# A mixture-of-experts router whose token blocks become the stationary operand of TensorE

**Trace summary.** The page is one execution under the profiler, slowest core; times in us unless marked ns, Lnnn a source line. Parts: engine busy times, 40 slices in busy tenths (PEclk is TensorE's granted clock), DMA queues, the critical chain, the costliest instruction groups (busy, mean ns, idle before and its releaser), DMA issues. The chain is left out here.

```text
span 2473.2 us, 29924 instructions
## 1 busy us (share of the span) xinstructions
PE 2398.3 (97%) x12122; PEld 2009.5 (81%) x12123; DVE 1351.6 (55%) x1524; ACT 1025.6 (41%) x1183; POOL 209.1 (8%) x188
## 2 busy tenths in 40 slices
PE   7999999999999999999988999999999999999995
PEld 7888888888778788888855888888888888888884
DVE  5353434444345455445466666666666666666674
ACT  4532222222135344343322455454545445454553
POOL 0000000000000000000001101111111100111223
PEclk9999999999999999999999999999999999999998
DMA  7652433342433336334034566666666666666795
GB/s 274 247 180 92 154 118 136 119 136 89 166 120 111 128 120 221 120 132 139 20 103 145 187 216 211 218 221 218 213 215 217 194 211 214 217 221 220 253 317 197
DMA packets 259970, 434.75 MB, mean 176 GB/s; under 512 B 8648, under 2 KB 139776, under 8 KB 259888
## 3 DMA queue, kind: packets, MB, share of 16 engines
q1 hardware_dynamic: 235392, 345.56, 41.5%
q0 software_dynamic: 23200, 87.41, 11.0%
q10 hardware_dynamic: 1296, 0.62, 0.1%
HBM read 373.65 MB, written 59.90 MB: 175 GB/s over the span
## 5 line engine op out<-in xcount | busy, mean ns | idle before, releaser
L90 DVE TENSOR_TENSOR w_lo<-w_raw,w_hi 128x2048 fp32r<-128x2048 f32 x300 | 687.3, 2292 | 613.3 <-ACT w_hi L85 609.2
L85 ACT ACTIVATE w_hi<-w_raw 128x2048 fp32r<-128x2048 f32 x300 | 574.6, 1915 | 669.9 <-PE ps L202 600.1
L1859 PE MATMUL ps<-act_hi,w_hi 128*128 128x512 f32 x1024 | 363.5, 400 | 2.9 <-DVE act_hi L1682 2.9
L1859 PE MATMUL ps<-act_lo,w_hi 128*128 128x512 f32 x1024 | 362.0, 399 | 0.0
L200 PE MATMUL ps<-w_hi,q_hi 128*128 128x512 f32 x800 | 315.0, 394 | 8.7 <-DVE vin L1697 6.7
L202 PE MATMUL ps<-w_hi,q_lo 128*128 128x512 f32 x800 | 312.4, 390 | 0.0
L201 PE MATMUL ps<-w_lo,q_hi 128*128 128x512 f32 x800 | 312.3, 390 | 0.0
L1860 PE MATMUL ps<-act_hi,w_lo 128*128 128x256 f32 x1024 | 288.2, 281 | 0.0
L1860 PE MATMUL ps<-act_lo,w_lo 128*128 128x256 f32 x1024 | 287.6, 281 | 0.0
L1859 PEld LDWEIGHTS ps<-act_hi,w_hi 128*128 128x128 f32 x1024 | 193.1, 189 | 51.3 <-issue 3.2
L1859 PEld LDWEIGHTS ps<-act_lo,w_hi 128*128 128x128 f32 x1024 | 192.4, 188 | 47.8
(11 more groups left out here) (260 smaller groups left out, 3094.3 us busy)
## 6 DMA issues: line engine op xcount, KB each, us to landing
w_raw<-in_moe_w_gate SPq DMA_DIRECT2D x64, 1024.0 KB, 5.3
w_raw<-in_moe_w_up SPq DMA_DIRECT2D x64, 1024.0 KB, 5.3
w_raw<-in_moe_w_down SPq DMA_DIRECT2D x64, 1024.0 KB, 5.1
w_raw<-in_conv_w_in SPq DMA_DIRECT2D x48, 1024.0 KB, 5.2
w_raw<-in_conv_w_out SPq DMA_DIRECT2D x16, 1024.0 KB, 11.3
w_raw<-query_by_keys SPq DMA_DIRECT2D x16, 1024.0 KB, 6.6
w_raw<-values_by_output SPq DMA_DIRECT2D x16, 1024.0 KB, 8.9
h<-in_x SPq DMA_DIRECT2D x6, 2048.0 KB, 9.3
```

Source lines behind the costliest of these rows:

```text
L85: act.activation(self.hi[split], self.raw[raw], ACT.Copy).then_inc(self.hi_done, 1)
L90: dve.tensor_tensor(self.lo[split], self.raw[raw], self.hi[split].bitcast(F32), ALU.subtract).then_inc(self.lo_vector, 1)
L1859: pe.matmul(o, hi[:, k, c], xt[n][:, k, :], start=k == 0, stop=False)
```

**Timings so far.**

- median of 3 runs: 2473.33 us (2472.89 to 2474.81)
- profiled execution, its own time: 2474.99 us
- profiled execution, span: 2473.2 us
- PE busy: 2398.3 us, 97% of the span
- PE weight loads busy: 2009.5 us, 81%
- DVE busy: 1351.6 us, 55%
- ACT busy: 1025.6 us, 41%
- mean granted TensorE clock: 0.99

**Task.**

```python
def expert_choice_moe(xn, router, w_gate, w_up, w_down):
    cap = CAPACITY_FACTOR * s // N_EXPERTS            # 256 tokens per expert
    probs = jax.nn.softmax((xn @ router).astype(jnp.float32), axis=-1)
    aff, idx = lax.top_k(jnp.swapaxes(probs, 1, 2), cap)
...
def reference(...):                                   # SEQ 2048, D 1024, 16 experts, DEPTH 1, float32
    h = x
    h = h + short_conv_mixer(rms_norm(h, norm_mix), conv_w_in, conv_w, conv_w_out)
    h = h + memory_cross_attention(rms_norm(h, norm_xattn), rms_norm(mem, norm_mem), w_q, w_kv, w_o)
    h = h + expert_choice_moe(rms_norm(h, norm_ffn), router, w_gate, w_up, w_down)
    return rms_norm(h, norm_final)
```

**Patch.** The blocks of 128 tokens of `q_hi` and `q_lo` become the stationary side; the router's 32 columns (for `q_hi`) or 16 columns (for `q_lo`) are moved. For one tile that is 8 feature blocks times 4 token blocks times 2. The results have tokens on partitions, 32 columns for each token block, in one PSUM bank; a first matmul with a zero operand of 128 columns clears these columns, and all others accumulate. The copy of the logits and the turning matmuls go; VectorE adds the two halves in the bank (a copy and an addition) and scales them. In the first three tiles the bank is another one, the logits are read ahead of the next norm's statistics, and the wait of TensorE for the reader moves to the third of the next tile's first transposes.

```diff
+        zeros_b = const_rows[:, 0:P // 2].bitcast(BF16)
...
-        logits_t = junk[0:2 * E, 0:2, :].rearrange("p t d -> p (t d)").bitcast(F32)
...
+        def logits_bank(last):
+            return bank(0, 0 if last else 3)[:, 0:TB * 2 * E].rearrange("p (t e) -> p t e", e=2 * E)
...
                     if not last:
-                        act.wait_ge(routed, i + 1)
-                        act.activation(logits_t, bank(0, 0)[0:2 * E, :], ACT.Copy).then_inc(logits_out, 1)
-                    if not last:
                         turned_hi(i + 1)
                         split(14)
...
+                dve.wait_ge(rows_turned, 1)
+                constants(dve.memset(zeros_b, 0.0))
                 dve.wait_ge(consts_made, 6)
-                constants(dve.tensor_reduce(twice[:, :], ident[:, :].rearrange("p (m e) -> p e m", e=E), axis=X,
-                                            op=ALU.add))
...
                     def read_logits():
-                        dve.wait_ge(logits_turned, i + 1)
+                        dve.wait_ge(routed, i + 1)
                         dve.wait_ge(r_free, i + 1)
-                        dve.tensor_tensor(rt, bank(1, 0)[:, 0:TB * E].rearrange("p (t e) -> p t e", e=E),
-                                          rstd3.unsqueeze(2).to_broadcast([P, TB, E]), ALU.mult).then_inc(
+                        dve.tensor_copy(rt, logits_bank(last)[:, :, E:2 * E]).then_inc(halves_added, 1)
+                        dve.wait_ge(halves_added, 2 * i + 1)
+                        dve.tensor_tensor(rt, logits_bank(last)[:, :, 0:E], rt, ALU.add).then_inc(halves_added, 1)
+                        dve.wait_ge(halves_added, 2 * i + 2)
+                        dve.tensor_tensor(rt, rt, rstd3.unsqueeze(2).to_broadcast([P, TB, E]), ALU.mult).then_inc(
                                               logits_read, 1)
...
                         add_half(1 - n, 1)
+                        read_logits()
                         rms(chain, i * 16 + 24, i * 2 + 3, rstd)
-                        read_logits()
                         turned_lo(i + 1)
                         split(14)
                     else:
-                        def logits_from_bank():
-                            dve.wait_ge(routed, i + 1)
-                            dve.tensor_copy(logits_t, bank(0, 0)[0:2 * E, :]).then_inc(logits_out, 1)
-
-                        rms(chain, i * 16 + 16, i * 2 + 2, rstd3, logits_from_bank)
+                        rms(chain, i * 16 + 16, i * 2 + 2, rstd3)
                         read_logits()
...
                     pe.wait_ge(added, i * 8 + 2)
-                    turn_rows(n, 0, 0)
+                    turn_rows(n, 0, 0, lambda k: pe.wait_ge(logits_read, i + 1) if k == 2 else None)
                     pe.wait_ge(added, i * 8 + 4)
-                    pe.wait_ge(logits_read, i + 1)
                     turn_rows(n, 1, 1)
...
                     for k in range(KB):
                         if last:
                             pe.wait_ge(n3_lo, i * KB + (k + 1))
-                        pe.matmul(bank(0, 0)[0:2 * E, :], r_pair[:, k, :], q_hi[:, k, :], start=k == 0, stop=False)
-                        ins = pe.matmul(bank(0, 0)[0:E, :], r_pair[:, k, 0:E], q_lo[:, k, :], start=False,
-                                        stop=k == KB - 1)
+                        if k == 0:
+                            pe.matmul(bank(0, 0 if last else 3)[:, 0:TB * 2 * E], ones_b[:, :], zeros_b,
+                                      start=True, stop=False)
+                        for t in range(TB):
+                            c = slice(t * P, (t + 1) * P)
+                            pe.matmul(logits_bank(last)[:, t, :], q_hi[:, k, c], r_pair[:, k, :], start=False,
+                                      stop=False)
+                            ins = pe.matmul(logits_bank(last)[:, t, 0:E], q_lo[:, k, c], r_pair[:, k, 0:E],
+                                            start=False, stop=k == KB - 1 and t == TB - 1)
                     ins.then_inc(routed, 1)
-                    if not last:
-                        pe.wait_ge(added, i * 8 + 12)
-                    pe.wait_ge(logits_out, i + 1)
-                    for t in range(TB):
-                        ins = pe.matmul(bank(1, 0)[:, t * E:(t + 1) * E], logits_t[:, t * P:(t + 1) * P],
-                                        twice[0:2 * E, :], start=True, stop=True)
-                    ins.then_inc(logits_turned, 1)
```

More of the change, by code:

```diff
@@ L170, in build @@
     r_pair = sb("r_pair", [P, KB, 2 * E], F32R)
-    twice = sb("twice", [P, E])
     probs = sb("probs", [P, SEQ // P * E])
@@ L279, in front @@
             sem("turned"), sem("scored"), sem("maxed"), sem("exped"), sem("p_done"))
-        routed, logits_out, logits_turned, logits_read, shifted, r_exp, probs_done = (
-            sem("routed"), sem("logits_out"), sem("logits_turned"), sem("logits_read"), sem("shifted"), sem("r_exp"),
-            sem("probs_done"))
-        logits_t = junk[0:2 * E, 0:2, :].rearrange("p t d -> p (t d)").bitcast(F32)
+        routed, halves_added, logits_read, shifted, r_exp, probs_done = (
+            sem("routed"), sem("halves_added"), sem("logits_read"), sem("shifted"), sem("r_exp"), sem("probs_done"))
         tiles = [b[:, :].rearrange("p (t d) -> p t d", t=TB) for b in (h, vin)]
@@ L834, in add_half, with rms @@
                                           ALU.add).then_inc(added, 1)
-                def rms(chain, count, number, rstd, meanwhile=None):
+                def rms(chain, count, number, rstd):
                     dve.wait_ge(at_squares, count)
@@ L839, in rms @@
                     dve.tensor_scalar(var, tmp, 1.0 / D, RMS_EPS, ALU.mult, ALU.add).then_inc(at_var, 1)
-                    if meanwhile is not None:
-                        meanwhile()
                     dve.wait_ge(at_root, number)
```

**Predicted.** TensorE was taken as the limit through the attention tiles. Three middle tiles at about 1.1 us (3.3) and 1.7 in the last made +5.0, 2478.3 us; the clock risk lifted it to 2479, between 2474.5 and 2492.

**After the run.** Change in run time: +0.76%.

The changed kernel took 2491.76 us (median of 4 runs), beside 2473.5 us before (median of 4 runs): a ratio of 1.0076, 95% interval [1.0063, 1.0088], or 18.3 us more. The profiled execution spans 2490.2 us, 17.0 us above the 2473.2 of before.

What follows compares the result with a forecast made beforehand.

Steps and rivals of the forecast that it cites:

- The sum at full clock, +5.0 us: Whole kernel: three middle tiles grow about 1.1 us each, 3.3 in all, and the last 1.7, giving 2478.3 us.
- its largest term: Router in each tile: 64 matmuls with 128-column weight loads at about 0.11 us, plus the zeroing matmul, make 7.1 us.
- The prediction's way to a faster kernel: Router weight loads: if they take half of 0.11 us, 64 need 3.8 us and the time is 2466; faster 0.08.
- The wait for the reader of the logits: Middle tiles: the third pair of transposes waits for three short VectorE reads, 0.2 us more.
- The clock, 3 chances in 10: Thin matmuls, then transposes, may bring TensorE to 1.2 GHz in each tile, at 3 to 5 us a tile.
- The last tile, forecast at +1.7 us: Last tile: 7.1 us of matmuls, 0.35 to the reader, two extra VectorE operations; logits and routing 1.7 us later.

**Why the prediction had the direction right and the size wrong.**

**Main cause.** The kernel became 18.3 us slower mainly because the new router is 64 thin matmuls (16 or 32 moved columns, a 128-column weight load each) in an unbroken row, and during them the TensorE clock fell to 1.2 GHz, where it stayed through most of the transposes behind. Over the first three tiles it was low for 30.7 us, before for 6.8. With the same matmuls merely cut in four pieces between dense product matmuls the clock stayed at 2.4 GHz in these tiles and the kernel ran at 1.0030 [1.0017, 1.0042] of before instead of 1.0076 [1.0063, 1.0088]: 11.3 of the 18.3 us go with the placement alone.

**The sum at full clock, +5.0 us: its largest term was right.** It priced 64 matmuls by rows with equally wide loads, 0.11 us each, and 0.11 is what they take while the clock is up. That the moved columns don't set this pace is shown: with four times as many (128 and 64) a pair still took 0.22 to 0.23 us. That the load does, and not a fixed cost of each matmul, is not shown, as no run changed the load's width alone. The Trainium skill, "TensorE: Matmul & The Clock Gate", section "LDWEIGHTS (loading the stationary operand)", gives P / 1.2 ns as the time to load P columns; the estimate from it is 107 ns for 128 columns, and the trace agrees: at full clock the loads followed each other at 0.11 us. The prediction's way to a faster kernel, a load in half of that time, is refuted by the same 0.11 us.

**The wait for the reader of the logits, 0.2 us a tile: too small.** With the thin matmuls cut in four pieces, and so the clock up, TensorE waited 0.47 us for the logits' reader and another 0.5 us for the VectorE split that now stands behind it. A middle tile costs 2.5 us more at full clock (150.5 us from tile to tile against 148.0), not 1.1: 0.9 for the longer router, 1.0 for the two waits, 0.6 not assigned.

**The clock, 3 chances in 10 and left out of the likeliest case: the step that failed.** The prediction named the mechanism, a fall to 1.2 GHz in each tile, and priced it at 3 to 5 us a tile, but its sum has the clock hold, and the chance only lifted 2478.3 to 2479: 5.5 us more than before, where 18.3 were measured. The clock fell in all four tiles, 3.9 to 5.3 us behind the start of the router, with TensorE busy all the time in the first three. From the first router to the last it took 14.4 us longer than before, where the sum had 3.3. The row it was read from, 0.73 between 1264 and 1270 us, is one of an engine busy for 2.08 of 6 us and says little of one that is busy all the time. The better evidence was in the trace before: in its second and third tiles the clock was already low for 3.4 us each, in the transposes behind the old router's wait and its small matmuls. The size was fair: from the first router to the second it took 5.9 us more (153.9 against 148.0), of which 2.5 remain at full clock, which leaves 3.4 for 10 us at half of it. It isn't 5 because only the router lost in full (9.6 against 7.1 us); from the first transpose to the next product it was 1.1 us longer (5.97 against 4.90), as the slower transposes covered the two waits.

**The last tile, forecast at +1.7 us: half of what it measured.** The logits were ready 3.4 us later. The clock fell there too, 3.4 us ahead of the end of the router's matmuls, which is worth 1.7 (an estimate, half of the low time), so that the term holds for full clock. The new router in the last tile alone made the kernel slower by 3.7 us (1.0015 [1.0005, 1.0024]).

**The account.** 11.3 us for the placement of the router in the first three tiles, 3.7 for the last tile, and for the first three at full clock 3 times 2.5 less the 3.4 us that the falls of before had cost, 4.1: together 19.1, beside 18.3 measured. The remaining 0.8 lies within the intervals. The 11.3 is itself a difference of two measured times, so what is tested is the rest: 7.8 by these terms, 7.4 measured with the router cut in pieces.

**Length or thinness.** Length alone doesn't do it. With the old router doubled to the same length, 512 columns a matmul, the clock didn't fall once in the first three tiles. Among thin matmuls both matter here. With four times the columns for each (128 and 64) the clock was low for 20.5 us instead of 30.7. With half of the new matmuls left out (3.5 us of router) it fell only behind the router and was low for 10.2 us, and the kernel ran at 0.9973 [0.9963, 0.9982], 25 us below the change for 14 us of matmuls. What exactly the chip counts is left open.

**What to carry to other kernels.**

Read, for a stretch of TensorE, not only its busy time but the granted clock. Here a reformulation that replaced 16 matmuls of 512 columns by 64 thin ones cost 0.9 us a tile at full clock, and the clock that it took from itself and from the transposes behind cost 11.3 us over three tiles. Look first for short falls of the clock that the stage already has, and give a fall that you can name and price a place in the sum, not only a chance. Where such matmuls can't be avoided, try to spread them between dense ones: the change of order alone took 11.3 us off here, though the kernel stayed 7.4 us above the one before.

**What the runs showed that was not expected.**

- The clock falls on an engine that is 100% busy: 4.00 of 4.00 us busy, and a granted clock of 0.50.
- Matmuls with wide weight loads don't keep their pace when the clock falls: router matmuls went from 0.11 to 0.21 us each.
- One dense matmul of 512 columns for every eight thin ones didn't hold the clock (low for 37.6 us, the kernel at 1.0103); the thin matmuls cut in pieces of 16, with 12 dense ones between the pieces, left it at full speed (low for 0.0 us).
- Dense matmuls that do nothing useful, ahead of the wait and the transposes, removed the short falls that the kernel had before (6.8 us to 0.0), so that doubling the router cost 7.4 us and not the 14.5 of its length; 1.9 us of the difference are a wait for ScalarE that the longer router covered.
